# A hybrid convolution and attention layer: squares summed before TensorE, whole key weights first, two merge weight tiles in places of their own, last columns in two pieces

## What was changed

Nine things are changed:

- Own squares: GpSimd adds the eight squared feature tiles in three steps (four, two, one tile wide), and TensorE sums one tile per group of 128 columns where it summed eight.
- The key weights are loaded whole in three transfers ahead of the first token tile, where each half came in three, the second half behind token tile 3.
- The small loads for positions and rotary tables, which wait for "oss", are issued after token tile 15 and no longer ahead of tile 14.
- The transposes of the last four key blocks move from attention unit 0 to units 2 and 3, their rotary split to unit 3.
- The first "gg" sums move from the end of the last attention unit to its second step; the two go to banks 0 and 6.
- VectorE's low part of the first value weight tile moves ahead of the last output transpose's low part.
- Two merge weight tiles (mo 2 and 3) get raw places of their own, free once all scores are done; the tiles behind them shift by two in the four common places.
- In the last product the last 512 columns of the second token block are computed in two pieces of 256, in banks 3 and 4.
- Squares, gain product and partial sums of that block are done by those pieces.

```diff
 EARLY = 6
-HALF_K = KD // 2
-
-KEY_LOADS = [("ada", 0), ("kw", 0), ("xt", 0), ("ada", 1), ("xt", 1), ("ada", 2), ("xt", 2), ("ada", 3), ("xt", 3), ("kw", 1),
+
+KEY_LOADS = [("ada", 0), ("kw", 0), ("xt", 0), ("ada", 1), ("xt", 1), ("ada", 2), ("xt", 2), ("ada", 3), ("xt", 3),
              ("ada", 4), ("xt", 4), ("ada", 5), ("xt", 5), ("ada", 6), ("ada", 7), ("xt", 6), ("xt", 7), ("xt", 8), ("xo", 0),
...
 DEEP_FROM, DEEP_TO = TILE_AT[("w1", 1)], TILE_AT[("w1", KQ + 5 * KD)]
+LATE_RAW = [("mo", 2), ("mo", 3)]
 RAW_PLACE, RAW_TURN, RAW_BEFORE = [], [], []
 _held = {}
-_turn = [0] * DEEP
+_turn = [0] * (DEEP + len(LATE_RAW))
 for _s, _t in enumerate(TILES):
-    _p = (_s - DEEP_FROM + 1) % DEEP if DEEP_FROM <= _s < DEEP_TO else _s % RAW
+    if _t in LATE_RAW:
+        _p = DEEP + LATE_RAW.index(_t)
+    elif DEEP_FROM <= _s < DEEP_TO:
+        _p = (_s - DEEP_FROM + 1) % DEEP
+    else:
+        _p = (_s - (len(LATE_RAW) if _s > TILE_AT[LATE_RAW[-1]] else 0)) % RAW
     RAW_PLACE.append(_p)
...
 F_EARLY = 2
+GG_BANK = (0, 6)

...
         for i in range(max(len(GROUPS[u]) + 1, n_s)):
+            if (u, i) == (2, 0):
+                steps += [("key", 0, a) for a in range(KL)]
+            if (u, i) == (3, 0):
+                steps.append(("key", 0, KL))
             if i < n_s:
                 steps.append(("scores", u, i))
             if i < len(GROUPS[u]):
                 steps.append(("turn", u, i))
-            if u == len(A_UNITS) - 1 and i == len(GROUPS[u]):
+            if u == len(A_UNITS) - 1 and i == 1:
                 steps.append(("gg", 0, 0))
             if 1 <= i <= len(GROUPS[u]):
                 steps.append(("sum", u, i - 1))
-                if (u, i) == (0, 1):
-                    steps += [("key", 0, a) for a in (*range(KL), KL)]
-                if (u, i) == (0, 2):
+                if (u, i) == (3, 2):
                     steps.append(("split", 0, 0))
...
         m_lo = at("m_lo", R + 64, [KD, OWN], F32R)
+        raw_c = at("raw_c", R + 64, [2, 1024])
         m_a2 = at("m_a2", R + 72, [KD, OWN])
...

+        PIECES = [[slice(0, CH), slice(CH, D)], [slice(0, CH), slice(CH, CH + CH // 2), slice(CH + CH // 2, D)]]
+        PIECES_N = [0, 2, 5]
+        O_STEPS = [0, 6]
+
+        def merged_bank(tb, cols):
+
+            if cols.start % CH:
+                return psum[:, 4, 0:cols.stop - cols.start]
+            return psum[:, 2 * tb + cols.start // CH, 0:cols.stop - cols.start]
+
         blk = ctx.enter_context(nc.Block())
...

-            def load_keys(half):
-
-                first, end = half * HALF_K, (half + 1) * HALF_K
-                for a in range(KL):
-                    cols = slice(a * D + first * P, a * D + end * P)
-                    sp.dma_start(kw_raw[:, cols], kvw[:, cols]).then_inc(kw_in[half], 16)
-                cols = slice(KL * D + first * ROPE, KL * D + end * ROPE)
-                sp.dma_start(kw_raw[:, cols], kvw[:, cols]).then_inc(kw_in[half], 16)
+            def load_keys():
+
+                for cols in (slice(0, D), slice(D, KL * D), slice(KL * D, KD * KVW)):
+                    sp.dma_start(kw_raw[:, cols], kvw[:, cols]).then_inc(kw_in, 16)

             def load(s):
                 kind, i = t = TILES[s]
-                if s >= DEEP_FROM and RAW_PLACE[s] >= RAW and RAW_BEFORE[s] is None:
+                if t in LATE_RAW:
+                    sp.wait_ge(s_full, len(CHUNK_N))
+                elif s >= DEEP_FROM and RAW_PLACE[s] >= RAW and RAW_BEFORE[s] is None:

...
                 elif t[0] == "kw":
-                    load_keys(t[1])
+                    load_keys()
                 elif t[0] == "xo":
                     sp.dma_start(h_f[:], xo).then_inc(xo_in, 16)
                 else:
                     load(TILE_AT[t])
-            sp.wait_ge(p_full, unit("oss", 0) + 1)
-            sp.dma_start(half_mask[:], hmask.to_broadcast([P, HALO])).then_inc(pos_in, 16)
-            sp.dma_start(pos_i[:], pos).then_inc(pos_in, 16)
-            sp.dma_start(inv_f[:], invf.to_broadcast([P, HALF])).then_inc(pos_in, 16)
-            sp.dma_start(gkv_row[:], gkv.to_broadcast([P, KV_LORA])).then_inc(pos_in, 16)
             for s, t in enumerate(TILES):
                 if t in KEY_LOADS:
                     continue
                 load(s)
+                if t == ("xt", SB - 1):
+                    sp.wait_ge(p_full, unit("oss", 0) + 1)
+                    sp.dma_start(half_mask[:], hmask.to_broadcast([P, HALO])).then_inc(pos_in, 16)
+                    sp.dma_start(pos_i[:], pos).then_inc(pos_in, 16)
+                    sp.dma_start(inv_f[:], invf.to_broadcast([P, HALF])).then_inc(pos_in, 16)
+                    sp.dma_start(gkv_row[:], gkv.to_broadcast([P, KV_LORA])).then_inc(pos_in, 16)

...

+            pool.wait_ge(own_sq, KD)
+            for n, half in enumerate((4, 2, 1)):
+                if n:
+                    pool.wait_ge(sq_tree, n)
+                pool.tensor_tensor(squares[:, 0:half, :], squares[:, 0:half, :], squares[:, half:2 * half, :],
+                                   ALU.add).then_inc(sq_tree, 1)
             for step in range(TAB_STEPS):
...

-                if k % HALF_K == 0:
-                    act.wait_ge(kw_in[k // HALF_K], 16 * (KL + 1))
+                if k == 0:
+                    act.wait_ge(kw_in, 16 * (KL + 1))
                 act.wait_ge(col_step, k + 2)
...
                     extra("split_high", SB // 4 - 1)
+                elif what == "gg" and i == 0:
+                    act.wait_ge(gg_full, 1)
+                    act.activation(gg[:, 0:CH], psum[:, GG_BANK[0], :], ACT.Copy).then_inc(gg_up, 1)
                 elif what == "softmax" and u + 1 < len(A_UNITS):
                     exponentials(u + 1, 0, EXP_AHEAD if len(A_UNITS[u + 1]) == 1 else len(CHUNKS[u + 1]))
-            for i in range(2):
-                act.wait_ge(gg_full, i + 1)
-                act.activation(gg[:, i * CH:(i + 1) * CH], psum[:, 2 + i, :], ACT.Copy).then_inc(gg_up, 1)
+            act.wait_ge(gg_full, 2)
+            act.activation(gg[:, CH:D], psum[:, GG_BANK[1], :], ACT.Copy).then_inc(gg_up, 1)
             for f in range(F_EARLY, 4):
...
             for tb in range(TB):
-                for f in range(2):
-                    q = 2 * tb + f
+                for f, cols in enumerate(PIECES[tb]):
+                    q = PIECES_N[tb] + f
                     act.wait_ge(o_full, q + 1)
                     if q >= 2:
                         act.wait_ge(o_sq_r, q - 1)
-                    act.activation(sq_o[:, f, :], psum[:, q, :], ACT.Square, accum_out=o_ss[:, tb, f:f + 1]).then_inc(o_sq_r, 1)
-                act.wait_ge(o_step, 6 * tb + 2)
+                    act.activation(sq_o[:, q % 2, 0:cols.stop - cols.start], merged_bank(tb, cols), ACT.Square,
+                                   accum_out=o_ss[:, tb, f:f + 1]).then_inc(o_sq_r, 1)
+                act.wait_ge(o_step, O_STEPS[tb] + len(PIECES[tb]))
                 act.activation(o_t[:, tb, 1:2], o_t[:, tb, 0:1], ACT.Sqrt).then_inc(o_root, 1)
...
                     cols = slice(i * RUN, (i + 1) * RUN)
+                    if i == SB - 1:
+                        prepare(W_TILES[W_FINAL])
                     dve.wait_ge(late_hi, i - OL_EARLY + 1)
...

-            for f in range(F_EARLY):
-                prepare(W_TILES[W_FINAL + f])
+            prepare(W_TILES[W_FINAL + 1])
             for h in range(HEADS):
...
                 st = lambda n: o_t[:, tb, n:n + 1]
-
-                def gained(f):
-
-                    half = slice(f * CH, (f + 1) * CH)
-                    dve.wait_ge(o_sq_r, 2 * tb + f + 1)
-                    dve.tensor_tensor(o_fin[:, tb, half], psum[:, 2 * tb + f, :], gg[:, half], ALU.mult).then_inc(o_gained, 1)
-
-                dve.wait_ge(o_sq_r, 2 * tb + 1)
-                dve.tensor_scalar(st(0), o_ss[:, tb, 0:1], 1.0 / D, EPS, ALU.mult, ALU.add).then_inc(o_step, 1)
-                gained(0)
-                dve.wait_ge(o_sq_r, 2 * tb + 2)
-                dve.wait_ge(o_step, 6 * tb + 1)
-                dve.scalar_tensor_tensor(out=st(0), in0=o_ss[:, tb, 1:2], scalar=1.0 / D, in1=st(0), op0=ALU.mult,
-                                         op1=ALU.add).then_inc(o_step, 1)
-                gained(1)
+                for f, cols in enumerate(PIECES[tb]):
+                    dve.wait_ge(o_sq_r, PIECES_N[tb] + f + 1)
+                    if f == 0:
+                        ins = dve.tensor_scalar(st(0), o_ss[:, tb, 0:1], 1.0 / D, EPS, ALU.mult, ALU.add)
+                    else:
+                        dve.wait_ge(o_step, O_STEPS[tb] + f)
+                        ins = dve.scalar_tensor_tensor(out=st(0), in0=o_ss[:, tb, f:f + 1], scalar=1.0 / D, in1=st(0),
+                                                       op0=ALU.mult, op1=ALU.add)
+                    ins.then_inc(o_step, 1)
+                    dve.tensor_tensor(o_fin[:, tb, cols], merged_bank(tb, cols), gg[:, cols], ALU.mult).then_inc(o_gained, 1)
```

(52 more changed lines are left out.)

## The program it belongs to

```python
h = rms_norm(x, g_pre) * (1 + scale) + shift           # shift, scale, gate from c @ w_ada + b_ada
a_v, a_b, a_c, a_z, q_lat, kv_lat, k_rope, b_z, gate_a, gate_b = split(h @ w_in)
y_a = (silu(a_z) * a_b * causal_depthwise_conv(a_c * a_v, conv_w)) @ w_conv_out
q = rms_norm(q_lat, g_q) @ w_uq                        # 8 heads, 128 + 64 rotary
k, v = split(rms_norm(kv_lat, g_kv) @ w_ukv)
o = causal_attention(q, [k, rope(k_rope)], v)          # 2048 keys
y_b = (silu(b_z) * o) @ w_mla_out
m = sigmoid(gate_a) * y_a + sigmoid(gate_b) * y_b
x = x + gate * rms_norm(m @ w_out, g_post)
```

## Baseline

| what | value |
|---|---|
| time, median of 3 | 526.28 us (525.63 to 526.97) |
| profiled execution | 528.89 us, spans of the cores 521.3 to 527.1 us |
| profiled core | core 1, span 527.1 us, mean granted clock 0.981 |
| granted clock of the cores | 0.981 to 0.991 |
| PE busy | 493.5 us (94%) |
| DVE busy | 366.6 us (70%) |
| ACT busy | 278.1 us (53%) |
| POOL busy | 62.7 us (12%) |
| DMA | 89.54 MB, mean 170 GB/s |

### One profiled run, no edit

How to read it: one execution, slowest core, us unless ns; L and a number is a source line. 1 busy time by engine, 2 the same in 40 slices (tenths; PEclk the granted TensorE clock), 3 DMA queues, 4 the chain that set the end, 5 groups by cost and what they waited for, 6 DMA issues and landing times.

```text
span 527.1 us, 9291 instructions; the slowest of 8 cores (521.3 to 527.1 us)
## 1 busy us (share of the span) xinstructions
PE 493.5 (94%) x3542; PEld 468.5 (89%) x3542; DVE 366.6 (70%) x702; ACT 278.1 (53%) x554; POOL 62.7 (12%) x77
## 2 busy tenths in 40 slices
PE   2689999999999999999989999889999999989995
PEld 0679999999999999999989998779889898889974
DVE  2786467478887767699999885744666644677665
ACT  3346236556666568656755775433433334754362
POOL 1000000334343000069103100000000000000000
PEclk9989699999999999999999999999999999989998
DMA  7999743787687776455757645000223120445742
GB/s 201 312 335 316 232 143 104 230 289 251 214 294 244 262 255 201 156 166 155 252 173 240 181 141 160 0 2 2 80 81 121 39 83 1 160 123 160 237 119 80
DMA packets 25229, 89.54 MB, mean 170 GB/s; under 512 B 3297, under 2 KB 3681, under 8 KB 24418
## 3 DMA queue, kind: packets, MB, share of 16 engines
q1 hardware_dynamic: 25186, 88.96, 52.7%
HBM read 84.75 MB, written 4.19 MB: 169 GB/s over the span
## 4 chain that ended last, share of the span: by engine, by line
PE 53%; DVE 14%; ACT 3%; issue 3%; DVEq 0%; ACTq 0%
PE psum L1610 15%; PE psum L1611 15%; PE psum L1612 14%; DVE w_lo L785 4%; PE psum L1746 3%; ACT f_hi L910 2%; DVE lat L1298 2%; PE psum L1730 2%; PE psum L1732 2%; DVE f_lo L785 1%; DVE qt_lo L785 1%; PE psum L1691 1%; DVE m_a L1574 1%; DVE e_t L1572 1%; PE psum L1788 1%
## 5 line engine op out<-in xcount | busy, mean ns | idle before, releaser
L1610 PE MATMUL psum<-h_lo,w_hi 128*128 128x256 f32 (+1 forms) x472 | 135.7, 287 | 1.7 <-DVE w_lo L785 1.2
L1611 PE MATMUL psum<-h_hi,w_lo 128*128 128x256 f32 (+1 forms) x472 | 134.9, 286 | 0.0
L1612 PE MATMUL psum<-h_hi,w_hi 128*128 128x256 f32 (+1 forms) x472 | 134.2, 284 | 0.0
L1610 PEld LDWEIGHTS psum<-h_lo,w_hi 128*128 128x128 f32 x472 | 89.1, 189 | 2.8 <-issue 2.7
L1611 PEld LDWEIGHTS psum<-h_hi,w_lo 128*128 128x128 f32 x472 | 89.0, 189 | 0.1
L1612 PEld LDWEIGHTS psum<-h_hi,w_hi 128*128 128x128 f32 x472 | 88.8, 188 | 0.0
L785 DVE TENSOR_TENSOR w_lo<-raw,w_hi 128x1024 fp32r<-128x1024 f32 (+1 forms) x60 | 74.2, 1238 | 19.6 <-ACT w_hi L910 19.0
L910 ACT ACTIVATE w_hi<-raw 128x1024 fp32r<-128x1024 f32 (+1 forms) x60 | 62.2, 1036 | 10.4 <-PE psum L1612 8.1
L1458 DVE TENSOR_REDUCE row_max<-psum 128x1 f32<-128x512 f32 (+3 forms) x40 | 24.4, 611 | 41.4 <-PE psum L1732 27.5
L1083 ACT ACTIVATE pt_hi<-psum 128x512 fp32r<-128x512 f32 (+3 forms) x38 | 21.0, 554 | 53.9 <-PE psum L1746 53.9
L1610 PE MATMUL psum<-kn_lo,pt_hi 128*128 128x256 f32 x136 | 41.3, 304 | 1.8 <-DVE pt_lo L785 1.0
(11 more groups left out here) (264 smaller groups left out, 1252.1 us busy)
## 6 DMA issues: line engine op xcount, KB each, us to landing
raw<-in_w SPq DMA_DIRECT2D x46, 512.0 KB, 4.8
raw_b<-in_w SPq DMA_DIRECT2D x21, 512.0 KB, 6.1
ada_raw<-in_wada SPq DMA_DIRECT2D x16, 512.0 KB, 12.1
raw<-in_xt SPq DMA_DIRECT2D x16, 512.0 KB, 9.9
raw<-in_xall SPq DMA_DIRECT2D x9, 512.0 KB, 5.2
raw<-in_wada SPq DMA_DIRECT2D x8, 512.0 KB, 4.1
raw<-in_mo SPq DMA_DIRECT2D x8, 512.0 KB, 4.4
raw<-in_wo SPq DMA_DIRECT2D x8, 512.0 KB, 3.7
```

Source lines behind the costliest of these rows:

```text
L1610: pe.matmul(out_, a[0], b[1], start=start, stop=False)
L1611: pe.matmul(out_, a[1], b[0], start=False, stop=False)
L1612: return pe.matmul(out_, a[0], b[0], start=False, stop=stop)
```

## Forecast, written ahead of the run

TensorE was taken to bound the kernel nearly everywhere, busy 94% of the span. The terms 7.1 + 2.5 - 0.5 + 1.2 + 0.5 = 10.8 us, less 1 us for moved waits, gave 516.5 us, range 512.5 to 521.0 us.

## On the chip

Faster: a run takes 1.3% less time than it did.

The changed kernel takes 519.54 us where the kernel before takes 525.95 us: a ratio of 0.987, 95% interval 0.985 to 0.989, that is 1.3% faster. Its profiled execution took 518.79 us; the spans of the cores are 512.9 to 516.7 us, and the granted clock is 0.991 to 0.996 (before: 0.981 to 0.991).

A forecast was written before the change was run, and what follows sets the result against it.

The forecast's parts named there:

- The sum of squares: At "oss", 42 fewer records save 7.1 us of TensorE; key products behind at 2.4 GHz give 2.5 us; waiting costs 0.5 us.
- The wait: TensorE at "oss": GpSimd's sums take about 4.1 us, end about when TensorE asks at 53.8 us; 0.5 us of waiting allowed.
- The clock: Key products from 61.5 to 66.5 us run at 2.4 GHz if one-column products caused the 1.2 GHz level: 2.5 us back.
- The end of attention: Between last latent and value product: moving the low part off the path saves half of 2.35 us, 1.2 us.
- the moved transposes and gain sums: In attention: held at nothing, together with the two raw places, give or take 1 us, as TensorE did not wait there.
- The 1 us that it took off for moved waits: Whole kernel: 1 us deducted from the summed gain of 10.8 us, for waits that move elsewhere.
- The narrow last pieces: Kernel's end: halving one square of 0.60 us and one gain product of 0.68 us saves about 0.5 us.
- The way to no gain: Transfers saturated at 54 to 60 us delay later blocks, low clock comes anyway, first tiles late: 528 us; slower 0.04.
- The delay of the first tiles by the key weights: Kernel's start: 0.66 MB of key weights moved forward at 354 GB/s delays the first tiles by 1.9 us.

## Review

### Why the prediction was right in direction and 3 us too low

The main cause: the sum of the core's own squares over the features left TensorE. With that sum alone put back the kernel took 523.66 us, with the change 519.27 us, and before 525.83 us on the same chip: 4.4 of the 6.6 us. The second cause is the new order in and behind attention: with it alone put back the kernel took 521.78 us, 2.5 us more. If the two simply add, they make 6.9 us, and loads in another order, raw places and narrow pieces come to about nothing, give or take some 2 us; none of these three was put back by itself. In the traces 0.5 us is gained between the first gated head and the first merged tile (11.7 us before, 11.1 us after), and with the attention part put back it stays at 11.2 us; the two raw places may have brought it, which no run isolated.

**The sum of squares was sized at 7.1 + 2.5 us, less 0.5 us for a wait; it measured 4.4 us.** Removing 42 of 48 records of one-column products did what was forecast: their time went from 7.5 us to 0.9 us on the profiled core. Nor were the 7.1 + 2.5 us too large: with the sum asked for one block later, so that TensorE did not wait and no low clock came, the kernel was 9.1 us faster than with the full sum put back on TensorE. Two steps failed.

- The wait. The forecast scaled a lone GpSimd step of 1.16 us for 576 elements to 4.1 us for all three sums, and allowed 0.5 us. They took 6.88 us on the profiled core, and TensorE waited 1.9 to 2.2 us on the eight cores. GpSimd's time alone explains it: the squares were ready at 45.9 us and TensorE asked at 51.1 us, so sums of 4.1 us would have been done in time. GpSimd and VectorE were slow at the same time: on every core one VectorE row of 1.22 us took 2.4 to 3.4 us beside it, and no such row was above 1.23 us in the kernels without GpSimd's sums. The Trainium skill says the same in SBUF — State Buffer, section "SBUF: two separate sides": a VectorE operation with two SBUF inputs and a GpSimd operation that reads SBUF lock each other out of a shared pair of ports for a whole instruction. The trace agrees on VectorE's side, where the row that started at 46.32 us took 3.43 us. It fits on GpSimd's side as well: the last sum, 0.6 us by the forecast, started at 51.12 us, took 1.73 us, and the VectorE row that had started just before it ended at 52.19 us, 1.07 us later. That this is all that stretched 4.1 us to 6.88 us is read from the times and not tested, as no run here has GpSimd's sums without VectorE beside them.
- The clock. The forecast let the whole 1.2 GHz stretch, the low clock, go with the one-column products. It went on three cores of eight and was cut to 3.4 us on four; the profiled core kept 6.8 us, right behind the wait. With the sum asked for one block later, six records of one-column products and no wait, the clock stayed at 2.4 GHz on all eight cores, and the kernel took 514.54 us, 4.7 us less than the changed kernel. So the low clock followed either the long run of one-column products or TensorE's idle 2 us. With the long run (before, and twice with the sum put back) it came on 24 of 24 cores. With the wait, 1.9 to 2.6 us (the changed kernel on two chips, and with attention put back), it came on 17 of 24, so the wait does not always bring it. With GpSimd's sums alone in the kernel before, where TensorE waited only 0.6 to 1.4 us, it came on 2 of 8. With neither the long run nor a wait it came on none of 24. So it is the missing wait and not the later place that keeps the clock up: eight of these 24 cores ran a kernel that sums one squared tile at the old place, without GpSimd and without a wait (on a chip where the granted clock was 0.81 in places, but never 0.50).

Together these two account for the miss of this term. Where the forecast had 9.1 us, the profiled core waited 1.4 us more than allowed, and kept 6.8 us of low clock, half of which, 3.4 us, was not given back: 9.1 - 1.4 - 3.4 = 4.3 us, beside the 4.4 us measured.

**The core that the forecast read was not the typical one.** The rows came from the slowest core of one execution of 528.89 us, 2.6 us above the median of 526.28 us. Its low clock lasted 10.2 us; on four of the eight cores it was 6.8 us. A stretch of low clock that differs between cores has to be read on all of them. The same execution makes the 5.1 us gained before 90 us look large: on another chip the kernels with and without the sum on TensorE differ by 3.7 us there on the median core.

**The end of attention was sized at 1.2 us; the whole attention part measured 2.5 us.** In the traces it is 1.9 us on the median core, so a part of the 2.5 us can be scatter. The forecast named the low part of the first value weight tile, which stood between the last latents and the value product, and held the moved transposes and gain sums at nothing. With that part put back TensorE's waits for the softmax values, their low part and the low parts of the end's tiles sum to 6.4 us; in the changed kernel they sum to 3.0 us with the new wait for the gain sum, and two small waits of 0.3 us came in. The wait for the softmax values fell from 2.2 to 0.8 us and that for their low part from 1.0 us to nothing, which the forecast did not have. The 1 us that it took off for moved waits has a counterpart in the 1.4 us wait for the gain sum, but it was not worked out from one.

**The narrow last pieces were sized at 0.5 us.** From the last square's start to the end of the span the profiled core takes 516.7 - 511.12 = 5.6 us, and before 527.1 - 521.05 = 6.05 us. The square is 0.38 us instead of 0.60 and the gain product 0.42 instead of 0.68. But the last square starts later behind the first merged tile, 41.9 us against 41.7 us, and from that tile to the end of the span the median core takes 47.6 us, and before 47.7 us. So the traces show about 0.1 us of the 0.5 us; no run isolated it.

**The way to no gain was a saturated load queue.** The DMA share was about 1.0 from 50 to 60 us, and yet TensorE ran through this stretch without a gap in the kernel that sums one squared tile without GpSimd and in the one with the sum a block later. A full queue did not bound the stage. The delay of the first tiles by the key weights, sized at 1.9 us, is in the trace (the first high part of key weights starts at 12.15 us instead of 10.00), but block 7 ends only 0.3 us later than before on the median core, at 51.1 us instead of 50.8.

### What to carry to other kernels

Work taken off the busiest engine is only gone when its new place is done before it is asked for: here 4.7 us more lay in asking one block later. Price a GpSimd step next to VectorE work from a trace in which both run, not from a lone step. Before giving a stretch of low clock a price, read the granted clock on every core, and look for long runs of one-column products and for idle gaps just ahead of the stretch.

### What the runs showed of the hardware

- One-column float32 products are dear: 20 records, two to a product, in 2.00 us at full clock, so 0.2 us for a product of one column. While a row of 48 records ran, or within 0.1 us of its end, the granted clock fell to the 1.2 GHz level on all 24 cores of the three kernels that have it, though TensorE was not idle.
- A wait of TensorE of 1.9 to 2.6 us, with 6 such records behind it, was followed by the 1.2 GHz level on 17 of 24 cores; without the wait it came on none of 24.
- The low clock lasted 3.4, 6.8 or 10.2 us in all on a core, in each kernel of the first and the third chip in which it came.
- GpSimd's three sums of 1152, 576 and 288 elements took 6.9 to 7.6 us next to VectorE work. As an estimate from the Trainium skill, GPSIMD Engine Reference, section "Elementwise — side-by-side cycle accounting", whose 4,497 ns for 2,048 elements would make 4.4 us of 2,016, they should have taken 4.4 us; the measurement decides. A part of the difference is in the trace: the last sum took 1.73 us, of which 1.07 us passed while a VectorE row that had started before it ran on.
